# Attention maxima: ScalarE copies the first 512-key half to SBUF, VectorE takes the maximum of both halves in one scan

**Trace summary.** The page is one execution under the profiler, slowest core; times in us unless marked ns, Lnnn a source line. Parts: engine busy times, 40 slices in busy tenths (PEclk is TensorE's granted clock), DMA queues, the critical chain, the costliest instruction groups (busy, mean ns, idle before and its releaser), DMA issues. The chain is left out here.

```text
span 2259.2 us, 29209 instructions
## 1 busy us (share of the span) xinstructions
PE 2053.9 (91%) x10801; PEld 1440.5 (64%) x10801; DVE 1391.6 (62%) x2320; ACT 867.4 (38%) x1804; POOL 942.3 (42%) x498
## 2 busy tenths in 40 slices
PE   3899999879999999979938999998799999999798
PEld 1688988645555555538717889886455555555386
DVE  1777200496788788877508772004967887888774
ACT  1532311533555555442115223115345555554421
POOL 0311210134888788840003113102358887887400
PEclk8999999988999999989969999999899999999899
DMA  7332321100001111023374323211101101110343
GB/s 282 130 108 73 89 77 54 36 24 26 19 18 26 27 20 20 15 104 120 107 272 131 112 73 91 79 46 36 42 11 20 20 21 27 20 20 14 112 119 105
DMA packets 188759, 154.99 MB, mean 69 GB/s; under 512 B 125181, under 2 KB 152257, under 8 KB 186561
## 3 DMA queue, kind: packets, MB, share of 16 engines
q1 hardware_dynamic: 185424, 152.56, 22.3%
q10 hardware_dynamic: 3184, 0.47, 0.1%
HBM read 114.58 MB, written 38.42 MB: 68 GB/s over the span
## 5 line engine op out<-in xcount | busy, mean ns | idle before, releaser
L1188 POOL TENSOR_TENSOR prob_sums<-prob_sums,probs 128x1024 f32<-128x1024 f32 x246 | 586.4, 2384 | 72.2 <-ACT probs L1353 43.8
L1353 ACT ACTIVATE probs<-scores 128x512 f32<-128x512 f32 x672 | 360.8, 604 | 374.5 <-PE scores L1246 158.6
L567 POOL TENSOR_TENSOR w_lo<-w_stage,w_hi 128x512 fp32r<-128x512 f32 (+2 forms) x112 | 132.2, 1211 | 758.9 <-ACT w_hi L477 758.8
L1404 DVE TENSOR_REDUCE neg_max_parts<-work 128x1 f32<-128x512 f32 (+1 forms) x640 | 395.9, 684 | 67.4 <-PE work L1226 62.0
L418 PE MATMUL z_acc<-w_hi,h_hi 128*128 128x512 f32 (+1 forms) x640 | 238.5, 373 | 13.1 <-DVE h_lo L586 10.8
L418 PE MATMUL z_acc<-w_lo,h_hi 128*128 128x512 f32 (+1 forms) x640 | 235.6, 368 | 0.0
L418 PE MATMUL z_acc<-w_hi,h_lo 128*128 128x512 f32 (+1 forms) x640 | 235.4, 368 | 0.0
L675 DVE SCALAR_TENSOR_TENSOR oc<-h_tr,oc 128x512 f32<-128x512 f32 x10 | 6.4, 692 | 331.1 <-ACT oc L525 331.1
L418 PE MATMUL z_acc<-h_hi,w_hi 128*128 128x512 f32 (+1 forms) x480 | 173.3, 361 | 0.0
L418 PE MATMUL z_acc<-h_hi,w_lo 128*128 128x512 f32 (+1 forms) x480 | 172.4, 359 | 0.0
L418 PE MATMUL z_acc<-h_lo,w_hi 128*128 128x512 f32 (+1 forms) x480 | 172.1, 359 | 0.0
(11 more groups left out here) (239 smaller groups left out, 3687.3 us busy)
## 6 DMA issues: line engine op xcount, KB each, us to landing
w_stage<-in_w_in SPq DMA_DIRECT2D x80, 256.0 KB, 3.0
mod_w<-in_w_mod SPq DMA_DIRECT2D x16, 1024.0 KB, 14.6
z_scratch<-z_out SPq DMA_DIRECT2D x60, 256.0 KB, 2.0
cv<-u_scratch SPq DMA_DIRECT2D x20, 512.0 KB, 6.3
mod_w<-in_w_mod SPq DMA_DIRECT2D x16, 512.0 KB, 21.1
u_scratch<-z_out SPq DMA_DIRECT2D x32, 256.0 KB, 2.0
out_y_sample<-y_tiles SPq DMA_DIRECT2D x16, 512.0 KB, 5.1
q_rawA<-z_scratch SPq DMA_DIRECT2D x16, 320.0 KB, 4.2
```

Of the source, the lines that this page charges most:

```text
L567: pool.tensor_tensor(w_lo[:, n % RING, 0:cols], stage[:, n % STAGES, 0:cols], w_hi[:, n % RING, 0:cols].bitcast(F32), ALU.subtract).then_i ...
L1188: ins = pool.tensor_tensor(a, a, pr[:, n % NPB, :], ALU.add)
L1353: act.activation(pr[:, n % NPB, c * NB:(c + 1) * NB], sc[m % SCORE_BANKS][:, :], ACT.Exp, scale=SCALE[u]).then_inc(s["a_exp"], 1)
L1404: dve.tensor_reduce(dst, src, AX_X, ALU.max, negate=True).then_inc(s["a_wkdve"], 1)
```

**Old kernel.**

- median of 3 runs: 2262.05 us (2258.22 to 2262.11)
- span of the profiled execution: 2259.2 us
- TensorE busy: 2053.9 us (91%)
- VectorE busy: 1391.6 us (62%)
- ScalarE busy: 867.4 us (38%)
- GpSimd busy: 942.3 us (42%)

**Reference program.**

```python
s = jnp.einsum('bkgqd,bksd->bkgqs', qb, k).astype(jnp.float32) * scale
p = jax.nn.softmax(s, axis=-1).astype(v.dtype)
return jnp.einsum('bkgqs,bksd->bkgqd', p, v)
# B: the same for q1 k1 and q2 k2, then
a = jax.nn.softmax(s1, axis=-1) - lam32 * jax.nn.softmax(s2, axis=-1)
return jnp.einsum('bhqs,bhsd->bhqd', a.astype(v.dtype), v)
```

**Modification.** For each sample tile of a unit, ScalarE copies the first bank (512 keys) to one of two SBUF buffers. VectorE then runs one `tensor_tensor_scan` with maximum twice, over the second bank and that buffer; its last column is the maximum of all 1024 keys, and a small copy takes it to the table of maxima. The scan's output goes into the tile that holds reciprocal sums at other times. The pieces of `SLOTS` are dealt anew (the second and third group hold 6 and 8 pieces in place of 7 and 7), `MAX_COPIES` says after which steps ScalarE copies, and the C squares use a part of `oa` as scratch.

```diff
-SLOTS = (((0, 2), (2, 2), (4, 2)), ((6, 2), (8, 3), (11, 2)), ((13, 2), (15, 3), (18, 2)), ((20, 2), (22, 3), (25, 2)))
+SLOTS = (((0, 2), (2, 2), (4, 2)), ((6, 2), (8, 2), (10, 2)), ((12, 4), (16, 2), (18, 2)), ((20, 2), (22, 3), (25, 2)))
+MAX_COPIES = {3: (0,), 4: (1,), 5: (2, 3, 4), 6: (5,), 7: (6, 7)}
...
-        nmx = sb("neg_max_parts", [P, T, 3])
+        nmx = sb("max_parts", [P, T, 2])
...
+        first_half = sb("max_first_half", [P, 2, NB])
+        csq = mid["oa"][:, A_HEADS * HEAD_DIM // P - 1, 0:2 * C_HEADS * C_DV].rearrange("p (t c) -> p t c", t=2)
...
+            def keep_first_half(p, t):
+                i = PREP_MAX + 2 * t
+                act.wait_ge(s["a_work"], worked(p, i))
+                if p or t >= 2:
+                    before = (p, t - 2) if t >= 2 else (p - 1, TS + t - 2)
+                    wait_read(act, prep_use(before[0], PREP_MAX + 2 * before[1] + 1))
+                act.copy(first_half[:, t % 2, :], wk[prep_use(p, i) % WORK_BANKS][:, :]).then_inc(s["a_wkact"], 1)
...
+                        for t in MAX_COPIES.get(i, ()):
+                            keep_first_half(nxt, t)
...
+                    if i in firsts:
+                        continue
                     dve.wait_ge(s["a_work"], worked(p, i))
                     if m < 2 * TS:
-                        dst, src = nmx[:, m // 2, m % 2:m % 2 + 1], bank[:, :]
+                        t = m // 2
+                        wait_read(dve, prep_use(p, i - 1))
+                        if t:
+                            wait_read(dve, prep_use(p, i - 2))
+                        else:
+                            dve.wait_ge(s["a_out"], max(p, 1))
+                        dve.tensor_tensor_scan(rs[:, :], bank[:, :], first_half[:, t % 2, :], -3.0e38, ALU.max, ALU.max
+                                               ).then_inc(s["a_scan"], 1)
+                        dve.wait_ge(s["a_scan"], p * TS + t + 1)
+                        dve.tensor_copy(nmx[:, t, 0:1], rs[:, NB - 1:NB]).then_inc(s["a_wkdve"], 1)
+                        continue
```

More of the change, by code:

```diff
@@ L1073, in attention_block @@
         acc = sb("prob_sums", [P, 2, DEC_SEQ])
-        nmx = sb("neg_max_parts", [P, T, 3])
+        nmx = sb("max_parts", [P, T, 2])
         rs = sb("recip_sums", [P, NB])
         rsp = sb("recip_prompt", [P, P])
-        csq = sb("c_squares", [P, 2, C_HEADS * C_DV])
+        first_half = sb("max_first_half", [P, 2, NB])
+        csq = mid["oa"][:, A_HEADS * HEAD_DIM // P - 1, 0:2 * C_HEADS * C_DV].rearrange("p (t c) -> p t c", t=2)
         stats = sb("c_stats", [P, 3, T, C_HEADS])
@@ L1123, in attention_block @@
         place = {x: n for n, x in enumerate(uses)}
-        by_act = {n for n, (kind, p, i) in enumerate(uses) if kind == "prep" and (i < PREP_Q or i >= PREP_LAST)}
+        firsts = range(PREP_MAX, PREP_MAX + 2 * TS, 2)
+        by_act = {n for n, (kind, p, i) in enumerate(uses) if kind == "prep" and (i < PREP_Q or i >= PREP_LAST or i in firsts)}
         act_count, work_count = [0], [0]
@@ L1378, in _ @@
                     stand(0, i)
+                elif i in firsts:
+                    keep_first_half(0, (i - PREP_MAX) // 2)
             for p in range(UNITS):
@@ L1396, in maxima @@
                     bank = wk[prep_use(p, i) % WORK_BANKS]
+                    if i in firsts:
+                        continue
                     dve.wait_ge(s["a_work"], worked(p, i))
                     if m < 2 * TS:
-                        dst, src = nmx[:, m // 2, m % 2:m % 2 + 1], bank[:, :]
+                        t = m // 2
[9 more added lines that the diff above has]
+                        continue
                     else:
                         q0 = 2 * (m - 2 * TS)
-                        dst = nmx[:, q0:q0 + 2, 2] if q0 < TS else m_cols[u][:, TS:T]
+                        dst = nmx[:, q0:q0 + 2, 1] if q0 < TS else m_cols[u][:, TS:T]
                         src = bank[:, :].rearrange("p (t n) -> p t n", t=2)
-                    dve.tensor_reduce(dst, src, AX_X, ALU.max, negate=True).then_inc(s["a_wkdve"], 1)
+                    dve.tensor_reduce(dst, src, AX_X, ALU.max, negate=(q0 >= TS)).then_inc(s["a_wkdve"], 1)
                 wait_read(dve, prep_use(p, PREP_LAST - 1))
-                dve.tensor_reduce(m_cols[u][:, 0:TS], nmx[:, 0:TS, :], AX_X, ALU.min).then_inc(s["a_nm"], 1)
+                dve.tensor_reduce(m_cols[u][:, 0:TS], nmx[:, 0:TS, :], AX_X, ALU.max, negate=True).then_inc(s["a_nm"], 1)
             def weighted(p, o, r, first, n):
@@ L1839 @@
         + ["a_ones", "a_rawA", "a_rawB", "a_vA", "a_vB", "a_splitA", "a_splitB", "a_pv", "a_work", "a_wkdve", "a_wkact",
-           "a_nm", "a_exp", "a_scores", "a_out", "a_rs", "a_hiA", "a_hiB", "a_add", "a_last", "a_sum"]
+           "a_nm", "a_scan", "a_exp", "a_scores", "a_out", "a_rs", "a_hiA", "a_hiB", "a_add", "a_last", "a_sum"]
         + ["o_mixA", "o_mixB", "o_su0", "o_su1", "o_y", "o_x0", "o_x1", "o_st0", "o_st1", "o_wlo", "o_wlo_dve", "o_w0", "o_w1", "o_w2", "o_w3", "o_w4", "o_w5", "o_w6", "o_w7", "o_gp", "o_mloA", "o_mloB",
```

**Effect.** Change in run time: +2.6%.

The changed kernel took 2317.86 us (median of 4 runs, 2316.96 to 2323.52) beside 2261.24 us of the kernel before (median of 4 as well): the ratio is 1.0255, 95% interval 1.0241 to 1.0268. It is slower by 57 us, and outside the forecast range of 2254 to 2310 us. The profiled execution took 2317.64 us, its span is 2315.7 us; before, the span was 2259.2 us.

A forecast was written before the change was run, and what follows sets the result against it. TensorE was taken to bound the attention. A loss of 1.5 us in each of 14 B units and 0.1 in each of 16 A units, 21 + 1.6 us, less nothing for unit 0, gave 2285 us, range 2254 to 2310.

The forecast's parts named there:

- TensorE bounds the attention: In the attention: TensorE is busy 49.50 of 50 us, so the change gains only what TensorE waits for VectorE.
- The scan costs two slots of a reduce: On VectorE, per tile: the scan was assumed to take two reduce slots, 1.22 us, as each element needs the running result.
- A tile costs VectorE 1.35 us: On VectorE in preparing units: scan plus a small copy of 0.1 to 0.18 us, about 1.35 us against 1.22 before.
- Unit 0's lone tiles keep their pace: In unit 0, tiles prepared alone: no change of pace, so nothing was added or taken off for this unit.
- ScalarE's three copies after the exponentials of step 5: On ScalarE ahead of the casts: 1.65 us of copies where it idles 1.12 us, so exponentials and score bank come late.
- 1.5 us for each of the 14 B units that prepare another: In B units preparing another: late exponentials and a fuller third group on VectorE cost 1.5 us each, 21 us together.
- 0.1 us for each A unit: In the 16 A units: more scores cover the lateness, so each loses only 0.1 us, 1.6 us together.
- The strongest way to the other side: Rival: scan at 0.61 us, tile at 0.75, VectorE waits gone, about 2250 us; faster by over 0.2% was given 0.16.

**Why the prediction was right in its direction and wrong in its size.**

The main cause of the measured 57 us is that the change gives TensorE, which bounds the attention, two slower partners at once. VectorE's scan with its small copy takes 1.55 us a tile where two reduces took 1.22, and ScalarE has eight copies of 0.60 us more in each unit, in line with the exponentials. Four kernels separate the two. With an elementwise maximum of 0.69 us in place of the 1.22 us scan (it leaves out the maximum along the keys, and so takes only one column of each half) the kernel took 2292.8 us; with ScalarE's copy cut to one column (0.16 us) 2302.1 us; with both 2274.2 us; the change as it is takes 2317.9 us and the kernel before 2261. So the scan is worth 25 to 28 us and the copies' time 16 to 19 us. The last 13 to 14 us stay with neither. They lie mostly in units 7 and 8 of each layer, where in the profiled launch of the kernel with both costs made light TensorE's granted clock fell to 0.50; in unit 8 it did so because the copies' place in line, and not their time, made the exponentials late.

- TensorE bounds the attention and waits for VectorE and ScalarE only at the edges: right. The one unit of a layer that prepares no other took 22.53 us before and 22.54 after; every other unit lost time.
- The scan costs two slots of a reduce, 1.22 us: right, it took 1.224 us, beside 0.692 us for an elementwise maximum of the same operands. The Trainium skill, "DVE: opcode table, instruction layouts, handler registers and perf-mode slots", section Datapath and trigger behaviour, has the scan at half throughput; the trace agrees, with a ratio of 1.77 between whole instructions.
- A tile costs VectorE 1.35 us: too little. Scan, copy and the waits between them make 1.55 us from scan to scan, 0.33 us above the reduces and not 0.13. The small copy was counted at 0.1 to 0.18 us and its hand-overs at nothing; from the end of a scan to the start of the next there are 0.33 us.
- Unit 0's lone tiles keep their pace, so it loses nothing: wrong, by that same term. There TensorE waits for VectorE, and unit 0 took 3.8 and 3.6 us longer in the two layers.
- ScalarE's three copies after the exponentials of step 5 make the next exponentials late, and TensorE waits for a score bank: right as a mechanism, seen as a wait of 0.73 us in a B unit. It was given most of the blame, and had the smaller part: between kernels that differ only in the length of the copy a B unit differs by 0.86 us, between those that differ only in the scan by 1.15 us.
- 1.5 us for each of the 14 B units that prepare another: measured 2.0 us in a steady one (26.68 to 28.71 us), 15.2 us a layer in place of 10.5.
- 0.1 us for each A unit, as their longer scores cover the lateness: this is the step that failed most. They do not cover it. A steady A unit lost about 0.8 us (30.63 to 31.39); with the cheap maximum and the one-column copy it lost 0.2. The 14 A units that follow the two units 0 lost 20.1 us, where 1.4 were forecast for them; unit 8 alone lost 5.4 us in one layer and 4.6 in the other.
- Unit 8, the A unit in which ScalarE also takes a square root, was not thought of. ScalarE's two table loads, 1.28 us each, there stand behind the copies; the exponentials came so late that TensorE waited 2.81 us (0.53 before), its granted clock fell to 0.50 within that wait, and in the first layer it worked on at 0.50 for about 5 us. Shorter copies do not remove this: with copies of 0.16 us and the cheap maximum the wait was 2.94 us and the unit took 36.9 us, as each copy still waits for its piece. With the square root moved ahead of the copies the kernel took 2313.3 us, and the unit had half of its loss back. Without any work for the maxima on ScalarE unit 8 took 31.6 us (31.4 before), although the scan was still there.
- The strongest way to the other side, a scan at the reduce's pace, VectorE's waits (put at 0.7 us a B unit) gone and ScalarE's lateness hidden, at 2250 us: with an operation of 0.69 us in the scan's place and the copies kept, the kernel took 2292.8 us. There was little to gain and the lateness was not hidden. TensorE's products waited 0.2 us for VectorE in a steady B unit of the kernel before; with both costs made light they waited 0 us for VectorE and 1.1 us for the exponentials in place of 0.3, and the unit took 26.74 us beside 26.68.
- The new order of the pieces is not a cause: alone it gave 2261.1 us beside 2260.2. The new place of the C squares was not run alone. It is in every changed kernel, also in the one where unit 8 took 31.6 us and in the one where a steady B unit took 26.74 us, so it can cost little there.

Open: why unit 7 loses 2.8 us where other B units lose 2.0. It prepares an A unit with new keys, and ScalarE makes six casts of transposed keys in it that a steady B unit has not; it was 1.6 us longer already in the kernel before, which may leave it less slack, but no run tests that. Open too is what makes the clock fall in it. With both costs light it took 30.73 us in place of 28.30, and the clock fell to 0.50 at 736 us after waits of TensorE of 0.31, 0.65 and 0.41 us. The kernel before and the changed kernel have the same three waits there, at a clock of 1.00. Nor was it measured how much ScalarE's waits in line cost in a steady unit, as the kernel without them loaded VectorE.

**What to carry to other kernels.**

To take work off an engine that is not the bound gains nothing but the waits on it, here 0.2 us a B unit. First price the new instruction together with its dependent follow-up, from start to start, and compare that with the pace (not the duration) of what it replaces. Copies put on a helper engine that works in order delay what comes behind them, by their waits as well as by their time, so look for the one unit in which something long, such as a table load, already stands there. Sum unit by unit: units 7 and 8, two of the sixteen in a layer, made 16 of the 58 us that the attention lost.

**What the runs showed of the hardware.**

- A dependent pair on VectorE (a 128x512 scan, then a 128x1 copy of its last column) repeats every 1.55 us, though the two are busy for 1.22 + 0.15 us.
- ScalarE's copy from PSUM took 0.16 us for one column and 0.60 us for 512.
- The two costs added up almost exactly in a steady B unit (1.15 + 0.86 against 1.97 us), where TensorE's waits for two different rings of banks come one after the other.
- Within a wait of 2.81 us TensorE's granted clock went from 1.00 to 0.50 (2.4 to 1.2 GHz), and eight products that take 1.94 us took 3.59 us.
- The longest wait alone does not tell whether the clock falls: with a wait of 1.32 us in unit 8 it stayed at 1.00, and in unit 7 the same waits of 0.31, 0.65 and 0.41 us left it at 1.00 in one layer and saw it fall in the other, in one launch of one kernel. That unit then took 31.47 us in place of 29.92.
